# A hybrid conv/pool trunk layer on eight cores: build-time list scheduling, host-laid weights and DMA transposes

## What was changed

- Every operation gets a cost in nanoseconds (`c`, for a DMA also `nbytes`). A list scheduler runs once at build time over the dependency graph and sets the order of every engine; operations marked `chain` keep their stated order of issue.
- The host lays gate, up and input weights out by column chunk, so that one chunk's row on a partition is 1024 contiguous floats, and lays the running states out by channel, padded; both states are loaded and stored in that layout, without transposes on TensorE.
- All tiles but the first 8 of the first feed-forward (43 of 51 by the code) are transposed by a DMA from SBUF to SBUF. The copies out of PSUM of the other 8 alternate between VectorE and ScalarE.
- The first loads, the first two groups of the first block (in halves of 256 tokens), and the groups of the last block (in 512, 512, 512, 256, 256, 128 tokens) are ordered and cut anew; the end normalizes in place. TensorE gets 24 small matmuls at the very beginning.

```diff
+NHP = 4
+PE_TILES = 8
...
+    def schedule(self):
+        users = {o: [] for o in self.order}
+        left = {}
+        for o in self.order:
+            left[o] = len(o.deps)
+            for d in o.deps:
+                users[d].append(o)
+        issued = {o: [] for o in self.order}
+        last = {}
+        for o in self.order:
+            if o.chain:
+                if o.eng in last:
+                    issued[last[o.eng]].append(o)
+                    left[o] += 1
+                last[o.eng] = o
+        ready = {e: [] for e in self.ENGS}
+        at = {}
+        for o in self.order:
+            if not left[o]:
+                at[o] = 0.0
+                ready[o.eng].append(o)
+        free = {e: 0.0 for e in self.ENGS}
+        lines = {"sp": 0.0, "pool": 0.0}
+        out = {e: [] for e in self.ENGS}
+        todo = len(self.order)
+        while todo:
+            pick = None
+            for e in self.ENGS:
+                for o in ready[e]:
+                    t = max(free[e], at[o])
+                    if pick is None or (t, o.gidx) < pick[0]:
+                        pick = ((t, o.gidx), o)
+            (t, _), o = pick
+            e = o.eng
+            ready[e].remove(o)
+            out[e].append(o)
+            free[e] = t + o.cost
+            if o.dma:
+                q = max(lines["sp"], lines["pool"]) if o.nbytes > 100000 else 0.0
+                go = max(t + o.cost + 700, q)
+                o.done = go + o.nbytes / 290.0 + (6000 if o.fn.__name__ == 'transpose_dma' else 1500)
+                lines[e] = go + o.nbytes / 290.0
+            else:
+                o.done = t + o.cost
+            todo -= 1
+            for u in issued[o]:
+                left[u] -= 1
+                at[u] = max(at.get(u, 0.0), free[e])
+                if not left[u]:
+                    ready[u.eng].append(u)
+            for u in users[o]:
+                left[u] -= 1
+                w = o.done + (self.LAT[e] if (u.eng != e or o.dma) else 30)
+                at[u] = max(at.get(u, 0.0), w)
+                if not left[u]:
+                    ready[u.eng].append(u)
+        self.byeng = out
+        return max(o.done for o in self.order)
...
+    ffn1_gate = din("ffn1_gate", [22, 128, 1024])
+    ffn1_up = din("ffn1_up", [22, 128, 1024])
+    ffn1_down = din("ffn1_down", [22, 128, 1024])
...
+    def warm_up(e):
+        ins = None
+        for _ in range(24):
+            ins = e.matmul(ps[5][:, 0:128], lhsT=idb[:, :], rhs=idb[:, :], start=True, stop=True)
+        return ins
+    P.op("pe", warm_up, reads=[("idb",)], writes=[("ps", 5)], c=24 * 107)
...
+        src = W[c0:c0 + nb].rearrange("j p f -> p j f")
+        dst = ring[:, s, 0:nb * 1024].rearrange("p (j f) -> p j f", j=nb)
+        unit_ops[s] = P.op("pool", lambda e: e.dma_start(out=dst, in_=src), dma=True,
+                           writes=[("ring", s)] + [("ringc", s, jj) for jj in range(4)] * (s < 2),
+                           after=after, c=900, nbytes=nb * 128 * 4096, chain=True)
...
+    def load_first_jj(jj, after=()):
+        for W, s_ in ((ffn1_gate, 0), (ffn1_up, 1)):
+            src = W[jj]
+            dst = ring[:, s_, jj * 1024:(jj + 1) * 1024]
+            unit_ops[("jj", s_, jj)] = P.op("pool", lambda e, dst=dst, src=src: e.dma_start(out=dst, in_=src),
+                                            writes=[("ringc", s_, jj)], dma=True, after=after, c=900,
+                                            nbytes=128 * 4096, chain=True)
...
+
+    def norm_B(tt):
+        k = hp_of[tt]
+
+        def transpose_dma(e):
+            return e.dma_start_transpose(out=hT[:, :, tt * 128:(tt + 1) * 128], in_=hp[:, k, :])
+        last_t[0] = P.op("sp", transpose_dma, reads=[("hp", k)], writes=[("hT", tt)], dma=True, c=1240, nbytes=262144)
...
+    def norm(tt, gi, pe=False):
+        nA1(tt)
+        nA2(tt)
+        nA3(tt, gi)
+        (norm_B_pe if pe else norm_B)(tt)
+
+    load_x(0)
+    load_x(1)
+    load_gbc(0, norm_ffn1)
+    load_x(2)
+    load_x(3)
+    load_first_jj(0, after=(xload[1],))
+    for tt in range(4):
+        norm(tt, 0, pe=True)
+    for jj in range(1, 4):
+        load_first_jj(jj)
+    load_x(4, after=(unit_ops[("jj", 1, 2)],))
+    for tt in range(5, 8):
+        load_x(tt)
+    load_unit(ffn1_down, 0, 4, slot=2)
+    load_x(8, after=(unit_ops[2],))
+    for tt in range(9, NT):
+        load_x(tt)
...
+    FGL = [(0, 512, [0, 1, 2, 3]), (512, 512, [4, 5, 6, 7]), (1024, 512, [8, 9, 10, 11]),
+           (1536, 256, [12, 13]), (1792, 256, [14, 15]), (TP, TS, [16])]
...
+    def run_ffn(f, groups, last_groups, pre, post, block_start):
+        items = [(b, i, g) for b in range(len(BLOCKS)) for i, g in
+                 enumerate(last_groups if b == len(BLOCKS) - 1 else groups)]
+        prev = None
+        started = set()
+        for idx, (b, i, g) in enumerate(items):
+            for fn_ in pre.get((b, i), []):
+                fn_()
+            if f == 1 and b == 0 and i < 2:
+                halves = [ffn_GU_ops(f, b, (g[0] + h * 256, 256, g[2][2 * h:2 * h + 2]), idx % 2, h * 256) for h in range(2)]
+                gu = [u for pair in zip(*halves) for u in pair]
+            else:
+                gu = ffn_GU_ops(f, b, g, idx % 2)
+            dd = ffn_D_ops(f, *prev) if prev is not None else []
+            interleave(gu, dd)
+            if b not in started:
+                started.add(b)
+                block_start(b)
+            if prev is not None and prev[0] == len(BLOCKS) - 1:
+                post(prev[1])
+            prev = (b, g, idx % 2)
+        for emit in ffn_D_ops(f, *prev):
+            emit()
+        post(prev[1])
...
+    def state_out(dst, src, ids):
+        out_dmas.append(P.op("sp", lambda e: e.dma_start(out=dst, in_=src), reads=ids, dma=True, c=420, nbytes=100000))
...
+    def finish_tile(tt):
+        nA1(tt)
+        nA2(tt)
         k = hp_of[tt]
...
+        P.op("dve", lambda e: e.scalar_tensor_tensor(out=xres[:, tt, :], in0=xres[:, tt, :], scalar=stat(k, 2),
+                                                     in1=gbc[:, 1, :], op0=ALU.mult, op1=ALU.mult),
+             reads=[("st", k), ("gbc", 1)], writes=[("x", tt, 0), ("x", tt, 1)], c=1290)
...
+    def block_start1(b):
         if b == 0:
-            load_after[0] = (P.byeng["pe"][-1],)
...
+            load_ffn_block(1, 1, after=(last_t[0],) if last_t[0] is not None else ())
...
+    pre1[(0, len(FG) - 1)] = [lambda: block_start1(0)]
+    run_ffn(1, FG, FG, pre1, lambda g: [norm(tt, 1) for tt in g[2]], block_start1_late)
+    load_gbc(0, norm_ffn2)
+    load_mix_units(["p", "o0", "o1"])
+    P.alias(MIX_SCR_IDS, FFN_SCR_IDS)
...
+        if g >= 1:
             mix_pool_mm(g - 1)
+        mix_conv(g, 0)
+        mix_pool_win(g)
+        mix_conv(g, 1)
+        if g >= 1:
+            mix_wout(g - 1)
+            for tt in mix_geom(g - 1)["tiles"]:
+                norm(tt, 0)
+        mix_pool_fin(g)
+        mix_conv(g, 2)
+        mix_conv(g, 3)
+        if g == 7:
+            state_out(ncp[:, :], vhalo[:, :, :].rearrange("p g e -> p (g e)"), [("vhalo", i) for i in range(4)])
+            state_out(npp.rearrange("p (g e) -> p g e", g=4), pext[:, :, 0:16], [("pext", gi) for gi in range(4)])
+    load_ffn_block(2, 0, slots=ffn2_slots(0))
+    mix_pool_mm(8)
+    mix_wout(8)
+    norm(16, 0)
+    state_out(ncs.rearrange("p (g e) -> p g e", g=4), vexts[:, :, :], [("vexts", i) for i in range(4)])
+    state_out(nps.rearrange("p (g e) -> p g e", g=4), pexts[:, :, :], [("pexts", i) for i in range(4)])
+    load_gbc(1, norm_final)
+    P.alias(FFN_SCR_IDS, MIX_SCR_IDS)
+
+    def block_start2(b):
+        if b == 0:
+            load_ffn_block(2, 1, parts="ud", slots=ffn2_slots(1), after=(P.byeng["pe"][-1],))
+            load_ffn_block(2, 1, parts="g", slots=ffn2_slots(1))
+        elif b + 1 < len(BLOCKS):
             load_ffn_block(2, b + 1, slots=ffn2_slots(b + 1))
 
+    run_ffn(2, FG, FGL, {}, lambda g: [finish_tile(tt) for tt in g[2]], block_start2)
+
+    P.schedule()
...
+    def by_column(w):
+        w = f32(w)
+        return np.ascontiguousarray(w.reshape(KC, 128, w.shape[1] // 128, 128).transpose(2, 1, 0, 3)).reshape(-1, 128, D)
...
+    def by_channel(s, width):
+        s = s.reshape(SSEQ, -1, 4, 128).transpose(3, 2, 0, 1)
+        s = np.pad(s, ((0, 0), (0, 0), (0, 0), (0, width - s.shape[3])))
+        return np.ascontiguousarray(s).reshape(128, 4 * SSEQ * width)
```

More of the change, by code:

```diff
@@ L44, in op @@
         o.val = 0
+        o.cost = c
+        o.nbytes = nbytes
         o.extra_waits = []
@@ L82, in alias @@
             st[1].extend(acc)
+    def schedule(self):
[56 more added lines that the diff above has]
+        return max(o.done for o in self.order)
     def finalize(self, nc, sems, dma_sems):
+        for e in self.ENGS:
+            for i, o in enumerate(self.byeng[e]):
+                o.eidx = i
         for o in self.order:
@@ L131, in emit_engine, with act_c, dve_c @@
```

(141 more changed lines are left out.)

553 lines of the change are left out of this document (100 added, 453 removed).

## The computation

```python
def layer_step(x, conv_hist, pool_hist, p0, ...):
    x = x + 0.5 * swiglu(rmsnorm(x, norm_ffn1), ffn1_gate, ffn1_up, ffn1_down)
    h = rmsnorm(x, norm_mix)
    proj = h @ w_in                      # (B,T,2048) = [B | C | u | p]
    ...
    conv_out, new_conv = short_conv(gc * u, conv_hist, conv_w)      # 3 taps, causal
    y_conv = gb * conv_out
    y_pool, new_pool = multi_scale_pool(p, pool_hist, p0, pool_w, pool_scale)  # windows 2, 4, 8, 16
    x = x + jnp.concatenate([y_conv, y_pool], axis=-1) @ w_out
    x = x + 0.5 * swiglu(rmsnorm(x, norm_ffn2), ffn2_gate, ffn2_up, ffn2_down)
    return rmsnorm(x, norm_final), new_conv, new_pool

def swiglu(h, w_gate, w_up, w_down):
    return (jax.nn.silu(h @ w_gate) * (h @ w_up)) @ w_down
```

## Baseline

| | |
|---|---|
| time, median of 3 runs (lowest to highest) | 1282.79 us (1282.42 to 1286.54) |
| profiled execution: span of the slowest core (all cores) | 1284.4 us (1266.5 to 1284.4) |
| TensorE busy | 1198.6 us, 93% of the span |
| VectorE, ScalarE, GpSimd busy | 596.5, 322.9, 162.6 us |
| bytes read from HBM | 93.63 MB |
| chain that ended last, share by TensorE | 83% |
| gate and up matmuls (line 454), down matmuls (line 484) | 685.7 us, 359.4 us |

### Its profile

One profiled execution on the slowest core, in us unless ns is written; L12 is line 12 of the kernel. 1 busy time (PEld: TensorE's weight loads), 2 busy tenths in 40 slices (PEclk: granted clock), 3 DMA queues, 4 the chain that ended last, 5 costly groups with the idle time before them and its releaser, 6 DMA issues.

```text
span 1284.4 us, 19776 instructions; the slowest of 8 cores (1266.5 to 1284.4 us)
## 1 busy us (share of the span) xinstructions
PE 1198.6 (93%) x6916; PEld 626.8 (49%) x6916; DVE 596.5 (46%) x933; ACT 322.9 (25%) x714; POOL 162.6 (13%) x283
## 2 busy tenths in 40 slices
PE   3869999999999999979999979999999999999994
PEld 1434544445445444567676744454454454444541
DVE  2345434334334354665555552643443343444567
ACT  3342111111111112664354444421111111111133
POOL 4210000000000001233324240000000000000022
PEclk9889999999999999999999999999999999999998
DMA  9870600600403114050000057016014031040024
GB/s 174 152 185 6 98 13 1 99 1 4 71 1 47 29 29 71 1 102 18 1 2 2 1 86 131 1 17 98 2 26 74 1 51 25 1 74 1 11 105 164
DMA packets 51281, 63.37 MB, mean 49 GB/s; under 512 B 12479, under 2 KB 39103, under 8 KB 51184
## 3 DMA queue, kind: packets, MB, share of 16 engines
q0 software_dynamic: 42768, 41.03, 21.4%
q1 hardware_dynamic: 8416, 21.08, 5.0%
HBM read 93.63 MB, written 9.50 MB: 80 GB/s over the span
## 4 chain that ended last, share of the span: by engine, by line
PE 83%; DMA 6%; DVE 4%; ACT 3%; issue 3%; POOL 1%; SPq 0%; DVEq 0%; ACTq 0%; POOLq 0%
PE ps L454 48%; PE ps L484 24%; PE ps L526 6%; DMA ring<-ffn_up 3%; PE ps L548 2%; DMA xres<-xp 2%; PE ps L704 2%; ACT hT L391 1%; PE ps L387 1%; DMA ring<-ffn_down 1%; DVE tbuf L660 1%; ACT hp L357 1%; DVE xres L491 1%; DVE hp L370 0%; DVE hT L844 0%
## 5 line engine op out<-in xcount | busy, mean ns | idle before, releaser
L454 PE MATMUL ps<-hT,ring 128*128 128x512 bf16 (+1 forms) x3520 | 685.7, 349 | 11.4 <-ACT hT L391 7.8
L454 PEld LDWEIGHTS ps<-hT,ring 128*128 128x128 bf16 x3520 | 319.2, 98 | 355.8 <-issue 20.0
L484 PE MATMUL ps<-ring,scr 128*128 128x512 bf16 x1496 | 359.4, 380 | 15.6 <-DVE xres L491 15.6
L462 DVE TENSOR_TENSOR scr<-scr,ps 128x512 bf16<-128x512 f32 (+1 forms) x220 | 133.5, 607 | 506.9 <-PE ps L454 443.2
L460 ACT ACTIVATE scr<-ps 128x512 f32<-128x512 f32 (+1 forms) x220 | 117.0, 533 | 755.5 <-PE ps L454 749.1
L491 DVE SCALAR_TENSOR_TENSOR xres<-ps,xres 128x512 f32<-128x512 f32 x408 | 275.9, 689 | 52.3 <-PE ps L484 45.7
L484 PEld LDWEIGHTS ps<-ring,scr 128*128 128x128 bf16 x1496 | 143.4, 98 | 180.4 <-issue 23.0
L526 PE MATMUL ps<-hT,ring 128*128 128x256 bf16 (+1 forms) x864 | 95.9, 269 | 4.4 <-ACT scr L649 3.1
L526 PEld LDWEIGHTS ps<-hT,ring 128*128 128x128 bf16 x864 | 80.4, 99 | 15.9 <-issue 5.9
L357 ACT ACTIVATE hp<-xres 128x1024 bf16<-128x1024 f32 x68 | 71.1, 1050 | 43.0 <-DMA xres<-xp 34.0
L370 DVE SCALAR_TENSOR_TENSOR hp<-xres,stt,gbc 128x1024 bf16<-128x1024 f32 x51 | 64.7, 1285 | 24.2 <-POOL stt L365 23.2
(11 more groups left out here) (86 smaller groups left out, 335.5 us busy)
## 6 DMA issues: line engine op xcount, KB each, us to landing
xres<-xp SPq DMA_DIRECT2D x16, 512.0 KB, 13.0
ring<-ffn_down POOLq DMA_DIRECT2D x8, 1024.0 KB, 10.0
ring<-ffn_gate POOLq DMA_DIRECT2D x7, 1024.0 KB, 10.0
ring<-ffn_up POOLq DMA_DIRECT2D x7, 1024.0 KB, 14.3
ring<-w_in POOLq DMA_DIRECT2D x4, 1024.0 KB, 10.4
yp<-hT SPq DMA_DIRECT2D x8, 512.0 KB, 2.7
ring<-ffn_gate POOLq DMA_DIRECT2D x4, 768.0 KB, 8.4
ring<-ffn_up POOLq DMA_DIRECT2D x4, 768.0 KB, 11.6
```

The lines of the kernel that those rows point to most:

```text
L454: ins = e.matmul(ps[bank][:, 0:N], lhsT=ring_gu(slot)[:, kc, jj * 128:(jj + 1) * 128], rhs=hT[:, kc, tok0:tok0 + N], start=(kc == 0), stop ...
L462: P.op("dve", lambda e: e.tensor_tensor(out=aT[:, buf, jj, 0:N], in0=sg[:, sk, 0:N], in1=ps[ub][:, 0:N], op=ALU.mult), reads=[("sg", sk), ...
L484: ins = e.matmul(ps[db][:, 0:512], lhsT=aT[:, buf, jj, ti * 128:(ti + 1) * 128], rhs=ring_dn(ds)[:, jj, dh * 512:(dh + 1) * 512], start=(j ...
```

## Forecast, written ahead of the run

The prediction took TensorE to bound the kernel and summed gains of 28 + 19 + 6 + 4 + 8 = 65 us, giving 1218 us, with 8 in 10 between 1192 and 1252 us.

## On the chip

The edit saved 5.0% of the run time.

| | before | after |
|---|---|---|
| time, median of 4 runs (lowest to highest) | 1283.46 us (1282.42 to 1286.54) | 1221.56 us (1219.57 to 1222.48) |
| ratio after to before, 95% interval | | 0.9502 (0.9478 to 0.9526) |
| profiled execution: span of the slowest core (all cores) | 1284.4 us (1266.5 to 1284.4) | 1220.7 us (1212.7 to 1220.7) |
| TensorE busy | 1198.6 us | 1173.4 us |

The kernel became 4.98% faster. The slowest core's span fell by 63.7 us: TensorE is busy 25.2 us less and idle 38.5 us less (85.8 us before, 47.3 us after).

The account below looks back on a forecast made before the run.

Parts of the forecast that it names:

- The transposes: On TensorE, 51 tiles take 33.7 us; 43 go to DMA, so about 28 us of work leaves TensorE.
- The start: First 147 us: reordered loads and half-size first groups let matmuls begin earlier, winning 19 of 38.6 us idle.
- The two middle stretches: Seam from first feed-forward to mixer (520 to 580 us) and mixer: scheduler fills 6 of 17.1 us idle.
- the start of the second feed-forward: The 50 us around it: whole-slot loads with long contiguous rows shorten the wait, 4 of 10.1 us idle.
- The end: Last 35 us: last block ends on one tile, not four, so less hangs behind; 8 of 17.4 us idle.
- The way to be slower: First block: nine DMA transposes, some 20 us each, delay matmuls about 100 us; some 1310 us; slower by over 0.3%: 0.08.

## Looking back

### Why the prediction came out right, and which of its terms didn't

**The main cause.** The kernel became 62 us faster (1283.5 to 1221.6 us) because TensorE, which sets the end, got 25 us less to do and waits 38 us less (85.8 us before, 47.3 us after). Times of kernels with one part changed are, here too, the ratio to the kernel before on the same chip times 1283.46 us; the changed kernel stands at 1219.5 us in these terms.

About 25 us are the worth of the DMA transposes: with all transposes back on TensorE the scheduled kernel took 1244.6 us. But they win only where the order suits them. Put alone into the kernel before, in its hand-made order, they made it 3.1% slower, about 40 us.

Of the 38 us of idle time, 28 lie behind the first block. There TensorE was idle 47.2 us before, 19.2 us with the change, 19.1 us with all transposes on TensorE, and 98.3 us with only the scheduler's call left out, in the order in which the program states its work (1381.5 us in all). So these 28 us are not the transposes', and the other parts don't give them without the scheduler's order. That all of them are the order's is not shown. The new groups at the end can have 2.6 us (with the groups of before put back, idle time at the end was 12.0 us rather than 9.4). The added buffers and the new layout of the states were put back alone in no run; TensorE's waits that name the states' buffers were 1.8 us before. Nor was the scheduler measured against a new order made by hand.

**The transposes, 28 us foreseen.** Nearly right in size. 27.1 us of them left TensorE by the group's busy time, but put back on TensorE they raised its busy time by less, 20.9 us in the mean of the eight cores, and the kernel's time by 25 us. The transposes of the running states and the 24 added matmuls were not counted; with all, the busy time fell by 25.2 us.

**The start, 19 us foreseen.** Mis-sized: TensorE's idle time before the second block fell by 10.5 us on the slowest core. The miss is one wait of 10.2 us that the scheduler itself made, by placing the scaling of the mixer's norm weights ahead of a copy that TensorE needed, on the belief that its load lands in 4.4 us; it took 14.1 us. With that load moved later the kernel took 1207.5 us and the second block began 8.6 us sooner. Much of what was won is the weight layout: with the old layout alone put back, the second block began 7.6 us later. The parts don't add up to the whole here: with all transposes back on TensorE it began 8.3 us later too.

**The two middle stretches, 6 us, and the start of the second feed-forward, 4 us, foreseen.** They belong together, since 5.2 of the 10.1 us that the prediction put to the second feed-forward (740 to 790 us) lie in the mixer, ahead of 764.2 us. Foreseen were 10 of 27.2 us; the idle time fell by 17.9 us, 4.3 in the rest of the first feed-forward and 13.6 from there to the early second feed-forward. Mis-sized: the prediction took the scheduler to have little to fill there, but many small waits went away. The largest group of them, 5.7 us in six waits for tiles to be normalized ahead of their transposes, was 0.5 us under the scheduler even with all transposes on TensorE. The reason given for the 4 us, a shorter wait for the second feed-forward's first weights, fell: on the slowest core TensorE waited 4.8 us for them after and 3.5 us before, in the mean of the cores 2.7 and 1.8 us. The long rows do help beside the new order, for with the old layout alone put back that mean was 4.4 us.

These 8 us above and the 8.5 us missing at the start nearly cancel, which is why the predicted sum of 65 us (1218 us) came so near the measured 62 (1221.6 us). That much is luck.

**The end, 8 us foreseen.** Idle time fell by 6.2 us behind the last up matmul, and by 3.9 us between the start of the second feed-forward and there. The reason given, that less hangs behind one tile than behind four, fell: with the groups of before put back at the end the ratio was the same (0.9503 to 0.9502). Ending on one small group moves matmuls ahead of the last up matmul; it hardly shortens the whole.

**The way to be slower** named a transpose of some 20 us in turn among the first loads, nine of them, and 100 us for it (nine times 20 us would be 180 us; how 100 came about isn't said). It did not happen in the changed kernel: the nine of the first block landed within 3.3 us each. Four later ones, at the starts of the mixer and of the second feed-forward, took 15.7 to 22.0 us, and no wait of TensorE ended at one. In the hand-made order it happened in part: the first two of the first block took 15.7 and 14.6 us, four at the second feed-forward 16.3 to 24.1 us, and TensorE waited up to 12.7 us for one.

### What to carry to other kernels

A transfer that takes work off the bounding engine wins only if it stands where the DMA engines have room: the same DMA transposes cost 40 us in an order that puts some of them among weight loads, and won 25 us in one where 38 of the 43 landed within 5.3 us. A build-time scheduler is as good as its durations; look in the trace for an in-order engine that sits behind an operation whose DMA landed late (here 10 us), and tie such loads to a later event. And count the end by the idle time of the bounding engine, not by the time after its last big group.

### What the hardware showed

- A DMA transpose of 128x1024 bf16 landed in 3.0 us at the least and 3.2 us in the median, with 1.23 us to issue. Next to weight loads it took far longer: in the changed kernel four took 15.7 to 22.0 us, and one of them 14.4 us to issue, where the DMA share was 1.06 and 1.07 (527 to 553 us, 715 to 735 us). From 568.6 to 690 us, at a share of 0.14, none took over 5.3 us. The Trainium skill (Advanced Engine Details and Errata, "X-Bar Transpose (TRN2)") says transposing DMAs are as fast as regular ones; here a store of 512 KB from SBUF to HBM landed in 2.6 us, and the transpose of half as many bytes in 3.2 us, so by the byte it was slower.
- A transpose is many small packets: the kernel with DMA transposes moved 47680 packets under 512 bytes, that with all transposes on TensorE 2272, about 1056 for each of the 43.
- A wait of TensorE can cost more than its length. In the kernel before with DMA transposes alone TensorE stood idle for 12.7 us, and the 16 matmuls of 128x512 behind it took 6.49 us, where 3.62 us is usual. The granted clock was 0.55 in those 6.45 us, mostly the lower of the two levels (1.2 GHz), and 1.00 right behind them. The same followed its four other waits for a transposed tile, of 3.4 to 9.8 us: 6.38 to 6.56 us for 16 such matmuls.

```profile
95.05:101.50 6.45, 6.45 (x17) 2.31 (x18) 0.00 (x0) 2.73 (x6) 0.74 (x2) 0.55 0.00 0
101.50:105.00 3.50, 3.50 (x18) 1.57 (x16) 2.07 (x3) 2.02 (x4) 2.21 (x6) 1.00 0.00 0
```
